# A single-core two-block transformer kernel: block ends rearranged, and unread TensorE products added to the first mixer's attention steps

## What was changed

Block ends:

- Chunk 7 of Y is read by ScalarE after its square, no longer by VectorE, in both kinds of end. `scaled_y(7)` waits for it.
- In mixers s = 0 and 2 `gating(s)` and `modulation(s + 1)` move ahead of the first `next_tile` of VectorE's `out_proj`. ScalarE's copy of the shift columns moves into its `out_proj`, and VectorE's low part of them (`shift_low`) behind the first four `add_square`.
- At feed-forward ends VectorE's `add_square` of chunk 6 goes ahead of its last `next_tile`.
- `residual` takes low(c-2) instead of low(c-1) between scaled_y(c) and added(c); low(6) and low(7) come at the end, ahead of the weight subtraction.
- ScalarE splits the weight tile in four quarters behind chunks 0 to 3, not whole behind chunk 3.
- TensorE's first loop takes the HH products of chunk kc before the HL products of chunk kc-1.
- ScalarE squares X for s = 2 into Y, without the ring.

First mixer: before the transposes of step i, `AB_SPARES[i]` unread 256-column products go into bank 6, 30 in all.

```diff
+AB_SPARES = (0, 0, 0, 0, 2, 2, 2, 1, 1, 1, 1, 2, 2, 1, 0, 0, 0, 0, 1, 2, 2, 2, 2, 2, 2, 2, 0)
...
             def stat_add(which, c):
...
-                mm(banks[6][:, 0:S], ones, SQ[c % 2][:, :], start=(c == 0), stop=(c == KC - 1)).then_inc(s_st, 1)
+                x = Y[:, c, :] if which else SQ[c % 2][:, :]
+                mm(banks[6][:, 0:S], ones, x, start=(c == 0), stop=(c == KC - 1)).then_inc(s_st, 1)
...
-                for kc in range(KC):
-                    q.wait_ge(s_hh, 8 * s + kc + 1)
-                    for b, h, l in two:
-                        for c in range(2):
-                            step_high(b, h, l, c, kc)
-                    q.wait_ge(s_hl, 8 * s + kc + 1)
-                    for b, h, l in two:
-                        for c in range(2):
-                            step_low(b, h, c, kc)
+                for kc in range(KC + 1):
+                    if kc < KC:
+                        q.wait_ge(s_hh, 8 * s + kc + 1)
+                        for b, h, l in two:
+                            for c in range(2):
+                                step_high(b, h, l, c, kc)
+                    if kc:
+                        q.wait_ge(s_hl, 8 * s + kc)
+                        for b, h, l in two:
+                            for c in range(2):
+                                step_low(b, h, c, kc - 1)
...
                         claim(6)
+                        if m == 0:
+                            spare(6, AB_SPARES[i])
                         q.wait_ge(s_ex, 2 * (g0 + j) + 2)
...
+            def quarter_high(i, part):
...
+                a = slice(part * n, part * n + n)
+                t = e.activation(wh[k % SPL][:, a], raw[i % RAW][:, a], ACT.Copy)
+                if part == 3:
+                    t.then_inc(s_hi, 1)
+                    at.split = i + 1
...
             def scaled_h(s):
                 if s < 4:
-                    q.wait_ge(s_modrd, 2 * s + 1)
-                    copy(HHX[:, :, S:S + 2], MOD[:, 0:KC].unsqueeze(2).to_broadcast([128, KC, 2])).then_inc(s_sh, 1)
                     q.wait_ge(s_a4, s + 1)
...
-                    if c == 3:
-                        split_high(at.tile + AHEAD - 1)
+                    if c < 4:
+                        quarter_high(at.tile + AHEAD - 1, c)
...
                             q.wait_ge(s_grp, GRP_END[k])
                             square(2 * s + 1, m, banks[5][:, 256:512])
+                            copy(Y[:, m, :], banks[5][:, 256:512]).then_inc(s_y, 1)
...
                     for c in range(1, KC):
                         scaled_y(c)
-                        low(c - 1)
+                        if c > 1:
+                            low(c - 2)
                         added(c, own.n)
+                    low(KC - 2)
+                    low(KC - 1)
                     split_low(at.tile + AHEAD - 1)
-                    low(KC - 1)
                     add_x_squares(n)
...
                 k = SPLIT[at.tile]
+                if s < 4:
+                    gating(s)
+                    modulation(s + 1)
                 next_tile()
...
                     add_square(s, c)
+                shift_low(s + 1)
...
                 add_square(s, 6)
-                q.wait_ge(s_grp, GRP_END[k + 3])
-                q.wait_ge(s_sq, SQ0[2 * s + 1] + 8)
-                read(7, 5)
                 next_tile()
```

More of the change, by code:

```diff
@@ L1109, in hybrid, with columns @@
                     two.append((banks[b], h, l))
-                for kc in range(KC):
-                    q.wait_ge(s_hh, 8 * s + kc + 1)
-                    for bank, h, l in two:
-                        for c in range(2):
-                            a, o = slice(1024 * c + 128 * kc, 1024 * c + 128 * kc + 128), bank[:, 256 * c:256 * c + 256]
-                            mm(o, h[:, a], HH[:, kc, :], start=(kc == 0 and c == 0), stop=False)
-                            mm(o, l[:, a], HH[:, kc, :], start=False, stop=False)
-                    q.wait_ge(s_hl, 8 * s + kc + 1)
-                    for bank, h, l in two:
-                        for c in range(2):
-                            a, o = slice(1024 * c + 128 * kc, 1024 * c + 128 * kc + 128), bank[:, 256 * c:256 * c + 256]
-                            t = mm(o, h[:, a], HL[:, kc, :], start=False, stop=(kc == KC - 1))
-                            if kc == KC - 1:
-                                t.then_inc(s_grp, 1)
+                def columns(kc, c):
+                    return slice(1024 * c + 128 * kc, 1024 * c + 128 * kc + 128)
+                for kc in range(KC + 1):
+                    if kc < KC:
+                        q.wait_ge(s_hh, 8 * s + kc + 1)
+                        for bank, h, l in two:
+                            for c in range(2):
+                                a, o = columns(kc, c), bank[:, 256 * c:256 * c + 256]
+                                mm(o, h[:, a], HH[:, kc, :], start=(kc == 0 and c == 0), stop=False)
+                                mm(o, l[:, a], HH[:, kc, :], start=False, stop=False)
+                    if kc:
+                        q.wait_ge(s_hl, 8 * s + kc)
+                        for bank, h, l in two:
+                            for c in range(2):
+                                a, o = columns(kc - 1, c), bank[:, 256 * c:256 * c + 256]
+                                t = mm(o, h[:, a], HL[:, kc - 1, :], start=False, stop=(kc == KC))
+                                if kc == KC:
+                                    t.then_inc(s_grp, 1)
                 rest = proj_T(m, HY_T[4:HY_PRE], 4, (2,))
@@ L1262, in split_high @@
                     e.activation(wh[k % SPL][:, 0:n], raw[i % RAW][:, 0:n], ACT.Copy).then_inc(s_hi, 1)
+            def quarter_high(i, part):
+                if at.split > i:
+                    return
+                k, n = SPLIT[i], width(TILES[i]) // 4
+                if part == 0:
+                    q.wait_ge(s_raw[i % RAW], 16 * (i // RAW + 1))
+                    q.wait_ge(s_grp, GRP_END[k - SPL])
+                a = slice(part * n, part * n + n)
[3 more added lines that the diff above has]
+                    at.split = i + 1
             def next_tile():
@@ L1308, in make_h @@
                         q.wait_ge(s_x, 8 * (s - 1) + c + 1)
-                        square(2 * s, c, X[:, c, :])
+                        e.activation(Y[:, c, :], X[:, c, :], ACT.Square).then_inc(s_sq, 1)
                 rstd(2 * s)
@@ L1348, in out_proj @@
                 next_tile()
+                if s + 1 < 4:
+                    q.wait_ge(s_modrd, 2 * s + 3)
+                    copy(HHX[:, :, S:S + 2], MOD[:, 0:KC].unsqueeze(2).to_broadcast([128, KC, 2])).then_inc(s_sh, 1)
                 for m in range(4):
@@ L1390, in ffn @@
                         square(2 * s + 1, m, banks[(2 + m) % 6][:, 0:256])
+                        copy(Y[:, m, :], banks[(2 + m) % 6][:, 0:256]).then_inc(s_y, 1)
             def transposed(m, cs=range(KC), ring=(4, 5, 6, 1, 2, 3), n0=0, scale_of=None):
@@ L1904, in scaled_y @@
                 def scaled_y(c):
+                    if c == KC - 1:
+                        q.wait_ge(s_y, 8 * s + KC)
                     g = G4[:, c:c + 1] if s < 4 else VEC[:, o + c:o + c + 1]
@@ L2524, in vector @@
                     ffn(s)
-                if s < 4:
+                if s < 4 and s % 2:
                     gating(s)
-                if s + 1 < 4 and s % 2 == 0:
-                    modulation(s + 1)
                 residual(s)
```

10 lines of the change are left out of this document (5 added, 5 removed).

## The computation

```python
h = rms_norm(x, norm_w[layer, 0, 0]) * (1.0 + scale) + shift
y = mixer(h)                                   # or swiglu(h)
x = x + gate * rms_norm(y, norm_w[layer, 0, 1])
```

## Where the time went without the edit

| | before |
|---|---|
| median of three runs, us | 1408.84 (1408.56 to 1415.88) |
| the profiled execution, us | 1409.02 |
| its span, first to last instruction, us | 1406.8 |
| TensorE busy, us (share) | 1324.2 (94%) |
| VectorE busy, us (share) | 965.9 (69%) |
| ScalarE busy, us (share) | 670.8 (48%) |
| chain that ended last: TensorE, VectorE, ScalarE, issue | 70%, 15%, 9%, 4% |

### One profiled run, no edit

The page is one execution under the profiler, slowest core; times in us unless marked ns, Lnnn a source line. Parts: engine busy times, 40 slices in busy tenths (PEclk is TensorE's granted clock), DMA queues, the critical chain, the costliest instruction groups (busy, mean ns, idle before and its releaser), DMA issues.

```text
span 1406.8 us, 24890 instructions
## 1 busy us (share of the span) xinstructions
PE 1324.2 (94%) x10464; PEld 1264.8 (90%) x10464; DVE 965.9 (69%) x1630; ACT 670.8 (48%) x1048; POOL 23.7 (2%) x50
## 2 busy tenths in 40 slices
PE   4899799999998999999999999999999998999997
PEld 3888689999987888999998988999999898899996
DVE  6766779986577668766458576776557755876654
ACT  4644355544453445454446364544435464554442
POOL 0000000000000000000000000000000000000000
PEclk9979899999999999999999999999999999999999
DMA  9937437876636554554563433454454332455351
GB/s 380 354 121 271 167 131 266 298 262 227 220 143 229 214 180 146 186 208 134 174 220 121 140 117 120 152 208 162 156 201 166 132 128 85 164 195 193 138 181 56
DMA packets 41628, 258.24 MB, mean 184 GB/s; under 512 B 4635, under 2 KB 6843, under 8 KB 17068
## 3 DMA queue, kind: packets, MB, share of 16 engines
q1 hardware_dynamic: 34752, 211.53, 42.2%
q0 software_dynamic: 6000, 43.20, 8.4%
q10 hardware_dynamic: 764, 1.92, 0.4%
HBM read 255.29 MB, written 1.08 MB: 182 GB/s over the span
## 4 chain that ended last, share of the span: by engine, by line
PE 70%; DVE 15%; ACT 9%; issue 4%; DMA 1%; DVEq 0%; SPq 0%; ACTq 0%
PE bank L617 21%; PE bank L619 21%; PE bank L618 21%; DVE t L1761 8%; PE bank L622 6%; ACT t L1262 3%; DVE t L1764 3%; ACT t L1271 3%; DVE t L1791 2%; DMA t<-wall 1%; ACT t L1415 1%; PE bank L889 1%; DVE t L2065 1%; DVE t L2100 1%; ACT t L1301 0%
## 5 line engine op out<-in xcount | busy, mean ns | idle before, releaser
L617 PE MATMUL bank<-t 128*128 128x256 f32 (+1 forms) x2832 | 807.5, 285 | 9.8 <-DVE t L1761 5.5
L619 PE MATMUL bank<-t 128*128 128x256 f32 (+1 forms) x2832 | 799.8, 282 | 0.0
L618 PE MATMUL bank<-t 128*128 128x256 f32 (+1 forms) x2832 | 798.9, 282 | 0.0
L1761 DVE TENSOR_TENSOR t<-t 128x2048 fp32r<-128x2048 f32 (+9 forms) x607 | 595.7, 997 | 281.3 <-ACT t L1262 226.2
L617 PEld LDWEIGHTS bank<-t 128*128 128x128 f32 x2832 | 535.6, 189 | 16.6 <-DVE t L1761 6.7
L618 PEld LDWEIGHTS bank<-t 128*128 128x128 f32 x2832 | 536.8, 190 | 0.8
L619 PEld LDWEIGHTS bank<-t 128*128 128x128 f32 x2832 | 535.9, 189 | 0.3
L1262 ACT ACTIVATE t<-t 128x2048 fp32r<-128x2048 f32 (+3 forms) x213 | 365.7, 1718 | 110.1 <-PE bank L619 97.4
L622 PE MATMUL bank<-t 128*128 128x256 f32 (+9 forms) x1762 | 280.9, 323 | 53.7 <-ACT t L1280 16.1
L622 PEld LDWEIGHTS bank<-t 128*128 128x128 f32 (+3 forms) x1762 | 225.6, 195 | 90.8 <-issue 43.8
L1271 ACT ACTIVATE t<-t 128x256 fp32r<-128x256 f32 (+2 forms) x162 | 70.1, 435 | 247.5 <-DVE t L1761 142.1
(11 more groups left out here) (89 smaller groups left out, 281.1 us busy)
## 6 DMA issues: line engine op xcount, KB each, us to landing
t<-wall SPq DMA_DIRECT2D x150, 1024.0 KB, 4.8
t<-wall SPq DMA_DIRECT2D x64, 704.0 KB, 4.1
t<-wall POOLq DMA_DIRECT2D x40, 1024.0 KB, 5.4
t<-wall SPq DMA_DIRECT2D x6, 512.0 KB, 3.9
t<-scratch SPq DMA_DIRECT2D x1, 2048.0 KB, 11.0
t<-wall SPq DMA_DIRECT2D x2, 576.0 KB, 3.8
t<-xin ACTq DMA_DIRECT2D x1, 1024.0 KB, 11.5
out<-t SPq DMA_DIRECT2D x4, 256.0 KB, 2.4
```

What stands on the lines that cost most here:

```text
L617: e.matmul(out, lh, rh, start=first, stop=False, skip_group_check=True)
L618: e.matmul(out, lh, rl, start=False, stop=False, skip_group_check=True)
L619: return e.matmul(out, ll, rh, start=False, stop=last, skip_group_check=True)
L1761: return e.tensor_tensor(out, a, b, op)
```

## On the chip

Run time went down by 0.92%.

The changed kernel takes 1397.58 us (median of four runs, 1395.3 to 1398.86), the kernel before 1408.70 in the same comparison: a ratio of 0.9908, with an interval of 0.9882 to 0.9934. That is 11.1 us less; 16.8 were forecast. 1397.58 lies in the stated range of 1384 to 1400, but above the 1388 to 1396 that belong to the forecast itself. The profiled execution took 1396.76 us.

A forecast was written before the change was run, and what follows sets the result against it. TensorE was taken to bound the block ends, VectorE to pace the attention. Ends 13.6 plus attention net 3.2 gave 16.8 us off 1409.02, so 1392 us predicted, own range 1388 to 1396, stated range 1384 to 1400.

The forecast's parts named there:

- the ends: Block ends of mixers and feed-forward blocks: earlier starts and loops at TensorE's rate save 13.6 us in all.
- mixers with modulation: Ends of the first and second mixer: loop ends at 209.45 instead of 212.74, 3.3 us each, 6.6 for both.
- without it: Ends of the third and fourth mixer, without modulation: 2.6 us each, 5.2 for both.
- feed-forward ends: Two feed-forward ends before the hybrids: TensorE's sum no longer waits for VectorE's addition, 0.9 us each, 1.8 for both.
- The ends costed at nothing: Before the second mixer TensorE is the bound; at the last end VectorE has no tile left to subtract: no gain.
- Rivals 2 and 5: 2: loops miss TensorE's rate, 1399, chance 0.13. 5: ends' freed time is waited away, near 1406 to 1409, chance 0.06.
- Start and loop: Two parts of the block ends' gain: earlier start of the loops, 6.6 us, and the loops' faster rate, 7.0.
- halving the work ahead of them removes most: First mixer's attention: fuller clock shortens VectorE's 7.3 us of waits for TensorE, returning 5 us.
- two batches of two products exposed: Attention: the gates' product (step 4) and last value products queue behind unread products, costing 4 x 0.446 = 1.8 us.
- The tests I named: Signs to check in block ends and attention: start gap 0.1 us, loop 11.5, VectorE's waits below 3, clock above 0.50.
- rival 1: Attention returns nothing: clock falls all the same, or products take back its gain, up to 6 us more; 1395–1401, chance 0.20.
- Rivals 3 and 4: 3: whole clock loss returns, 1376.5, chance 0.06. 4: attention's products all exposed at half clock, slower, 1422, chance 0.03.

The follow-up runs named there:

- experiment 4: The kernel after with all three loop edits undone (VectorE's order, TensorE's order, ScalarE's quarters), earlier start and products kept: 1403.74 us.
- experiment 11: The kernel after with only the read of chunk 7 undone, so VectorE copies it again: 1397.24 us.
- 12: The kernel after with gating, modulation and the shift columns put back between VectorE's last subtraction and the residual: 1397.51 us.
- 8: The kernel after with only VectorE's loop order undone, low(c-1) again between scaled_y(c) and added(c): 1398.51 us.
- 6: The kernel after with only ScalarE's quarters undone, the weight tile split whole behind chunk 3: 1400.09 us.
- 7: The kernel after with only TensorE's loop order undone, HL products of a chunk right behind its HH products: 1395.67 us.
- 10: The kernel after with only the 13 products of steps 5 to 13, and TensorE's order and ScalarE's quarters undone: 1394.57 us.
- Experiment 2: The kernel after without the unread products of steps 18 to 25, those of steps 4 to 13 kept: 1397.68 us.
- experiment 9: The kernel with only the 13 products of steps 5 to 13, plus twelve placed where TensorE idles in the compressed attention: 1391.92 us.
- 5: The kernel after with only the 13 unread products of steps 5 to 13 kept: 1393.0 us.
- experiment 3: The kernel after without the two unread products of step 4, the others kept: 1393.46 us.
- 1: The kernel after with all 30 unread products left out, block ends as changed: 1395.3 us.

## Looking back

### Why the prediction was right or wrong

**Right: the ends.** 13.6 us forecast, 14.0 measured, of which the forecast terms are 13.1. By terms: mixers with modulation 3.3 each, measured 3.20 and 3.20; without it 2.6, measured 2.53 and 2.50; feed-forward ends 0.9, measured 0.84 and 0.88. The ends costed at nothing (before the second mixer, the last one) changed by 0.01. One term was missing, and it makes the sum look better than it is: behind each of the two feed-forward ends the next work comes 0.45 to 0.5 us earlier, which experiment 4 gives back. The working was also right in its causes. The start of the residual was late for VectorE's chunk 7 (experiment 11) and for the small steps (12), the sum at the feed-forward ends for the addition (the rows, and by exclusion), and the loop ran at TensorE's rate once VectorE no longer waited for HH (8). Rivals 2 and 5 fall. Start and loop were forecast at 6.6 and 7.0, and came out at 5.8 and 8.2 by experiment 4; experiments 11 and 12 and the feed-forward ends give 3.4 + 0.7 + 1.7 for the start, the same 5.8. What I had not worked out is that two of the loop's three edits are idle: undone together with the third they cost the 3.4 us that are left of 8.2 when VectorE's order has taken 4.8, beside its new order nothing (6, 7, 10).

**Wrong: the attention.** The step that failed is "halving the work ahead of them removes most: I take 5 us. Against it I count two batches of two products exposed". Two steps shorter than before gave 3.05 + 0.72 = 3.8, not far from 5; the larger is the clock's return, the smaller I did not trace to its cause. The steps that grew took 0.91 + 0.56 + 0.22 + 2.09 + 1.56 = 5.3, not 1.8, and so the net was -1.6 instead of 3.2. Step 4's pair cost what a pair at full clock was priced at (0.91 for 0.89), and the last value products were exposed as said, but not at that price. The late products ran at half clock, where a pair costs 1.8, and I had them at 0.446 each, as if their own clock were sure; behind step 23 four of them cost 1.5 to 1.8 us beside a fall of the clock and 1.1 without one. Step 20's pair was not counted at all: I put it down to batches that "stand where TensorE waits for ScalarE anyway", though TensorE had work of 64 columns at a time waiting behind them, and VectorE the scores behind that. Experiment 2 shows that loss gone without its products and with the clock back earlier; experiment 9 shows that products at a true wait cost nothing, and 0.8 us where I took a wait for granted. Without late products the end of the mixer can lose as much: 1.3 us in experiments 2 and 5, where the clock was at half for 6.8 us instead of 3.4. What makes it fall there in one kernel and not in another was not tried and stays open.

**The tests I named.** The first scaled product 0.10 us behind the exponential: so it is. The loop about 11.5 us: 11.58. The sum right behind the square: 0.05. No change before the second mixer: 9.58 to 9.59 us from logarithm to logarithm. VectorE's waits for TensorE below 3 us: 6.6, wrong. The clock well above 0.50: 0.83, right, but I had tied rival 1 to a clock of 0.50, and rival 1 came about with the clock up: its second branch, "the products take back what it gives". That condition told nothing. The time is that rival's too (1395 to 1401, at a chance of 0.20), and not in the forecast's 1388 to 1396: that 1397.58 lies in the wide range says nothing for the working of the attention. Rivals 3 and 4 fall: nothing like 20 us came back, and 13.4 us of products cost at most 5.3.

The rule of the Trainium skill ("TensorE: Matmul & The Clock Gate", Terms) can now be held against a trace. Time at half clock fell from 85.3 x 0.24 x 2 = 40.9 to 86.5 x 0.10 x 2 = 17.3 us. By the rule that would give back half of the difference, 11.8 us; 3.8 came back. In this stage the trace does not agree with it: VectorE works for 61.0 of the 86.5 us and waits 10.5 for ScalarE's weight splits, and at the lower clock the two were 59.9 and 10.9, so neither gained by TensorE's clock.

### What to carry to other kernels

Price an unread product by what is queued behind it in its engine's list, and at the clock that this very place has had: put it ahead of a wait that TensorE has in any case, not ahead of work that another engine awaits, and look for that wait in the trace at each place where the line runs: the same four products cost nothing in one half of the queries and 0.8 us in the other. Where several engines share a loop, find the one that loses its lead; here one engine's order, a copy and the place of a few small steps and of one addition carried the gain of the ends, and two edits of the loop nothing. And compare kernels stretch by stretch between the same events: a gain of 0.3 us can be read that way from single profiles whose whole times differ by more than 3 us for other reasons.

### What the runs showed that I had not expected

**The clock falls at other places in other executions, also in code that no edit touched.** The third mixer takes 117.71 us in the profile after, with this row in it,

```profile
766.20:769.60 3.40, 3.40 (x18) 3.40 (x17) 3.40 (x6) 1.83 (x2) 0.00 (x0) 0.50 0.09 12
```

and 116.21 in experiment 3, where the clock at this place is full:

```profile
763.00:767.00 4.00, 2.80 (x23) 2.81 (x24) 3.86 (x7) 3.68 (x5) 0.00 (x0) 1.00 0.00 0
```

In the traces of 5, 7, 8, 9 and 12 it is 116.2 as well, without a fall there; in 1, 2, 6, 10 and 11 it is 117.7, with one. The second mixer ranges from 133.81 to 137.61 us over these kernels. Differences of this size, three times in a run, would make up the spread between runs of one kernel; this is inferred, as each kernel has one profile. The Trainium skill ("TensorE: Matmul & The Clock Gate", section "What's actually happening") says that the number of products that one kernel runs at the lower clock varies from run to run. The traces here agree as far as they go: they show it for one stretch of code in different kernels, not for one kernel twice.

**Two kernels run a long stretch of products 1% faster.** In experiments 7 and 10 the feed-forward blocks 1 and 2 take 175.53 us, in after and all other experiments 176.24. Sixty us of the first down projection, in the kernel after and in experiment 7:

```profile
326.00:386.00 60.00, 60.00 (x507) 60.00 (x507) 33.42 (x37) 25.52 (x25) 0.53 (x1) 1.00 0.63 224
```

```profile
326.00:386.00 60.00, 60.00 (x514) 60.00 (x513) 33.56 (x39) 25.93 (x26) 0.53 (x1) 1.00 0.64 227
```

The same products come every 0.1167 instead of 0.1183 us, at full clock and without a gap in either. The two have TensorE's old order in the first loop, more than 100 us earlier, and VectorE's new one; experiment 4 and the kernel before have both old and run at the slower pace. The cause stays open.
